# Expert gates spread in one pass, V tiles as stationary operand with tokens moving, and the gathered rows normalised inside the V pass

## The diff under test

The gates are spread in 40 groups, once, from U tile 84 on, with four matmuls of 128 columns each; the one-hot with the gate in it takes four fused VectorE instructions instead of two. U tiles 84 to 127 do not go into `W` but into four rotating buffers (`fresh`); their place in `W` is filled with ones, takes the gates, and is then multiplied by `fresh` (`blend`, 44 more VectorE instructions of 160 elements). The V pass has the V tile as stationary operand and 160 tokens of `W` moving, 16 matmuls a tile, so that its sums lie by feature and token. The sums over gathered rows begin in group 35 of 40, and their norm and turning stand inside the V pass, at tiles 122 and 125. Behind the V pass the norm of the 160 tokens is summed by matmuls with ones.

```diff
-    SCORES_AT, LISTS_AT, EXP_AT, HITS_AT = (12, 40), 82, (60, 80), (88, 4)
+    SCORES_AT, LISTS_AT, EXP_AT, HITS_AT = (12, 38), 78, (56, 75), 84
+    TURN_AT = (KEYS - 6, KEYS - 3)
+    LATE, GELU_AT, SUMS_AT = 84, HITS_AT + 34, 35
...
# ScalarE, U pass
-            fn(W[:, n, :], PS[:, n % 3, 0:ND], ACT.Gelu).then_inc(emptied[n % 3], 1)
+            if n == LATE:
+                a.wait_ge(lists_kept, 1)
+                fn(W[:, LATE:KEYS, :], ones[:, 0:1].unsqueeze(2).broadcast_to([P, KEYS - LATE, ND]),
+                   ACT.Copy).then_inc(ones_set, 1)
...
+            if n < LATE:
+                fn(W[:, n, :], PS[:, n % 3, 0:ND], ACT.Gelu).then_inc(emptied[n % 3], 1)
+            else:
+                if n >= LATE + 4:
+                    a.wait_ge(fresh_used, n - LATE - 3)
+                fn(fresh[:, n % 4, :], PS[:, n % 3, 0:ND], ACT.Gelu).then_inc(emptied[n % 3], 1)
...
# TensorE, gates
-                last = mm(PS[:, 5 + g % 2, 64 * q:64 * q + 64], hits2[g % 2][:, q, :], hits1[g % 2][:, q // 2, q % 2, :],
+                last = mm(PS[:, 6 + g % 2, P * q:P * (q + 1)], hits2[g % 2][:, q, :], hits1[g % 2][:, q, :],
                           start=True, stop=True)
...
# TensorE, V pass
-            for j in range(4):
-                mm(PS[:, j, :], W[:, n, 0:P], ring[:, r, 512 * j:512 * (j + 1)],
-                   start=(n == 0), stop=(n == KEYS - 1), skip_group_check=True)
-            for j in range(4):
-                last = mm(PS[32 * j:32 * j + 32, 4, :], W[:, n, P:ND], ring[:, r, 512 * j:512 * (j + 1)],
-                          start=(n == 0), stop=(n == KEYS - 1), skip_group_check=True)
+            for k in range(KC):
+                last = mm(PS[:, k // 3, ND * (k % 3):ND * (k % 3 + 1)], ring[:, r, P * k:P * (k + 1)], W[:, n, :],
+                          start=(n == 0 and k % 3 == 0), stop=(n == KEYS - 1), skip_group_check=True)
             last.then_inc(used[r], 1)
...
+            if n in TURN_AT:
+                part = TURN_AT.index(n)
+                if part:
+                    pe.wait_ge(half_kept, 1)
+                else:
+                    pe.wait_ge(spread_ready, 1)
+                for k in range(8):
+                    last = mm(PS[:, 6 + k // 4, P * (k % 4):P * (k % 4) + P],
+                              h2n[:, P * (8 * part + k):P * (8 * part + k + 1)], spread0, start=True, stop=True)
+                last.then_inc(fT_done, 1)
+        for part, (k0, k1) in enumerate(F_CHUNKS):
+            pe.wait_ge(fsq_ready, part + 1)
+            if not part:
+                pe.wait_ge(half_kept, 2)
+            for k in range(k0, k1):
+                last = mm(PS[:, 7, 0:ND], ones, fsq[:, k, :], start=(k == 0), stop=(k == KC - 1))
+        last.then_inc(ssq_done, 1)
...
# VectorE
+            for q in range(4):
+                last = v.tensor_scalar(hits1[b][:, q, :], iota, lists[:, 0, t0 + q:t0 + q + 1],
+                                       lists[:, 2, t0 + q:t0 + q + 1], ALU.is_equal, ALU.mult)
+            last.then_inc(hits_ready, 1)
...
+        def blend(n):
+            dve.wait_ge(emptied[n % 3], FILLS_U[n % 3] + n // 3 + 2)
+            dve.wait_ge(w_ready, n - LATE + 1 if n - LATE < GROUPS - 2 else GROUPS)
+            v.tensor_tensor(W[:, n, :], W[:, n, :], fresh[:, n % 4, :], ALU.mult).then_inc(fresh_used, 1)
...
+        kept_keys(LATE)
         for g in range(GROUPS):
             find_hits(g)
+            if g >= 2:
+                blend(LATE + g - 2)
+            if 99 + g < P:
+                expert_products(99 + g, 100 + g)
...
+            if g >= SUMS_AT:
+                expert_sums(g - SUMS_AT, g - SUMS_AT + 1)
...
             if g:
                 weigh(g - 1)
         weigh(GROUPS - 1)
+        for n in range(LATE + GROUPS - 2, KEYS):
+            blend(n)
+            expert_sums(GROUPS - SUMS_AT + n - (LATE + GROUPS - 2), GROUPS - SUMS_AT + n - (LATE + GROUPS - 2) + 1)
+        expert_sums(GROUPS - SUMS_AT + KEYS - (LATE + GROUPS - 2), P)
...
+        gain_chunks(9, 15)
...
+        own(gain_chunks(0, 9))
+        dve.wait_ge(fg_ready, 1)
+        norm(3, P, NT, 7)
+        for k0 in (0, 8):
+            part = fg[:, k0:k0 + 8, :]
+            own(v.tensor_tensor(part, part, rstd[:, P:NT].unsqueeze(1).broadcast_to([P, 8, ND]), ALU.mult))
+            v.tensor_tensor(xT[:, k0:k0 + 8, P:NT], xT[:, k0:k0 + 8, P:NT], part, ALU.add).then_inc(y_ready, 1)
```

More of the change, by code:

```diff
@@ L140, in build @@
     negtri, mask2 = cst[:, C_NTRI:C_NTRI + P], cst[:, C_MASK:C_MASK + 2 * P]
-    suffix, fold = cst[:, C_SUF:C_SUF + P], cst[:, C_FOLD:C_FOLD + P]
+    suffix = cst[:, C_SUF:C_SUF + P]
     negtri32 = cst[0:NS_TOK, C_NT32:C_NT32 + NS_TOK]
@@ L193, in build @@
     small = big[:, 18432:20480]
-    FREE_Q, FREE_SCR = 9728 // ND, 16384 // ND
+    FREE_Q = 9728 // ND
     h2n = vF[:, 0:D]
@@ L198, in build @@
     e1d, e2d, gate1, e1s, e2s = (cst[:, C_NTRI + n * P:C_NTRI + (n + 1) * P] for n in range(5))
+    fresh = cst[:, C_NTRI:C_NTRI + 4 * ND].rearrange("p (n t) -> p n t", n=4)
     v16 = small[:, 0:256].rearrange("p (k n) -> p k n", n=TOPK)
@@ L208, in build @@
     grec = mxs[:, 8:16]
-    fss = mxs[:, 16:19]
+    fss = mxs[:, 16:17]
     iota = cst[:, C_IOTA:C_IOTA + P]
     hits2 = [hT[:, 4 * n:4 * n + 4, 0:P] for n in range(2)]
-    hits1 = [hT[:, 8 + 2 * n:10 + 2 * n, 0:P].rearrange("p a (c i) -> p a c i", c=2) for n in range(2)]
-    spreads = [hT[:, n, P:2 * P] for n in range(3)]
-    fT = hT
+    hits1 = [hT[:, 8 + 4 * n:12 + 4 * n, 0:P] for n in range(2)]
+    spread0 = hT[:, 0, 0:P]
+    F_CHUNKS = ((0, 9), (9, KC))
+    fsq, fg = hT[:, :, P:NT], big[:, 0:KC * ND].rearrange("p (k t) -> p k t", t=ND)
     def sem(name):
@@ L241, in build @@
     vnT_done, vn_kept, pooled_ready, pmap_done = map(sem, ("vnT_done", "vn_kept", "pooled_ready", "pmap_done"))
-    sample_done, vnew_done, ognew_ready = map(sem, ("sample_done", "vnew_done", "ognew_ready"))
+    vnew_done, ognew_ready = sem("vnew_done"), sem("ognew_ready")
     a1_ready, hact_ready, zT_done, z_kept = map(sem, ("a1_ready", "hact_ready", "zT_done", "z_kept"))
@@ L249, in build @@
     sc_done, sc_read, gsub_ready, gexp_ready = map(sem, ("sc_done", "sc_read", "gsub_ready", "gexp_ready"))
-    uidx_ready, act_ready, gelu_ready, f_ready, fT_done, fT_kept, y_ready = map(sem, (
-        "uidx_ready", "act_ready", "gelu_ready", "f_ready", "fT_done", "fT_kept", "y_ready"))
+    uidx_ready, act_ready, gelu_ready, f_ready, fT_done, y_ready = map(sem, (
+        "uidx_ready", "act_ready", "gelu_ready", "f_ready", "fT_done", "y_ready"))
     gates_ready, lists_done, lists_kept, hits_ready, gw_done, w_ready = map(sem, (
         "gates_ready", "lists_done", "lists_kept", "hits_ready", "gw_done", "w_ready"))
-    sums_ready, folded, fvar_ready, froot_ready, spread_ready, fcopy_ready, quarter_ready = map(sem, (
-        "sums_ready", "folded", "fvar_ready", "froot_ready", "spread_ready", "fcopy_ready", "quarter_ready"))
+    ones_set, fresh_used = map(sem, ("ones_set", "fresh_used"))
+    sums_ready, fvar_ready, froot_ready, spread_ready, half_kept, fsq_ready, fg_ready = map(sem, (
+        "sums_ready", "fvar_ready", "froot_ready", "spread_ready", "half_kept", "fsq_ready", "fg_ready"))
     UNITS = 2 * HEADS
@@ L351, in _ @@
         stream_dense(peer_v.rearrange("(n p) d -> n p d", p=P), V0, KEYS)
-        for t, (c0, c1) in enumerate((TILE_COLS[1], TILE_COLS[2], TILE_COLS[0])):
+        for t, (k0, k1, c0, c1) in enumerate(((0, KC, 0, P), (0, 8, P, NT), (8, KC, P, NT))):
             sp.wait_ge(y_ready, t + 1)
-            sp.dma_start(y_out[:, :, c0:c1], xT[:, :, c0:c1]).then_inc(out_done, 16)
+            sp.dma_start(y_out[:, k0:k1, c0:c1], xT[:, k0:k1, c0:c1]).then_inc(out_done, 16)
         sp.wait_ge(kv_sent, 16)
@@ L572, in _ @@
                 a.wait_ge(sc_done, 6)
-            if n == FREE_SCR:
+            if n == LATE:
                 a.wait_ge(lists_kept, 1)
-            a.wait_ge(used[r], PEER.used0 + i + 1)
-            fn(W[:, n, :], PS[:, n % 3, 0:ND], ACT.Gelu).then_inc(emptied[n % 3], 1)
-        a.wait_ge(act_ready, 1)
-        fn(act, act, ACT.Gelu).then_inc(gelu_ready, 1)
+                fn(W[:, LATE:KEYS, :], ones[:, 0:1].unsqueeze(2).broadcast_to([P, KEYS - LATE, ND]),
+                   ACT.Copy).then_inc(ones_set, 1)
@@ new lines, in _ @@
+            if n == GELU_AT:
+                a.wait_ge(act_ready, 1)
+                fn(act, act, ACT.Gelu).then_inc(gelu_ready, 1)
+            a.wait_ge(used[r], PEER.used0 + i + 1)
+            if n < LATE:
[4 more added lines that the diff above has]
+                fn(fresh[:, n % 4, :], PS[:, n % 3, 0:ND], ACT.Gelu).then_inc(emptied[n % 3], 1)
@@ L581, in _ @@
+        r, i = dense_slot(V0 + 31)
+        a.wait_ge(used[r], PEER.used0 + i + 1)
+        a.wait_ge(f_ready, 1)
+        fn(big[:, 0:D], h2n, ACT.Square, accum_out=fss).then_inc(sums_ready, 1)
+        a.wait_ge(fvar_ready, 1)
+        fn(fss, fss, ACT.Sqrt).then_inc(froot_ready, 1)
```

(126 more changed lines are left out.)

## The program it belongs to

```python
def block(hb):
    q = (hb @ w_q).reshape(PEER_BLOCK, PEER_HEADS, 2, PEER_HALF)
    s = jnp.einsum('thcd,hckd->thck', q, sub_keys).astype(jnp.float32)
    s1, i1 = lax.top_k(s[:, :, 0], PEER_TOPK)
    s2, i2 = lax.top_k(s[:, :, 1], PEER_TOPK)
    ...
    gate = jax.nn.softmax(top, axis=-1)
    act = jax.nn.gelu(jnp.einsum('td,thkd->thk', hb, u_tab[eidx]).astype(jnp.float32), approximate=False)
    wts = (gate * act).astype(hb.dtype)
    return jnp.einsum('thk,thkd->td', wts, v_tab[eidx])
...
x = x + gt2 * _rmsnorm(f, g_post_ffn)
```

## Baseline

| what | value |
|---|---|
| time of the profiled execution | 2170.05 us |
| its span | 2168.3 us |
| PE busy | 2031.6 us (94%) |
| DVE busy | 1019.8 us (47%) |
| DMA moved | 784.93 MB, mean 362 GB/s |
| L1000, U pass, one matmul of 160 columns | 4096, mean 301 ns |
| L1016, V pass, 512 columns, 128 stationary | 1024, 471.7 us busy |
| L1019, V pass, 512 columns, 32 stationary | 1024, 136.4 us busy |
| L978, gate matmuls of 64 columns | 640, 84.2 us busy |
| L1388 DVE product with a gathered U row | 128, mean 2291 ns |
| L1399 DVE sum of a gathered V row | 128, mean 2350 ns |
| L1422 DVE gates into `W`, 256 elements | 80, mean 422 ns |
| L1407 DVE one-hots, 512 elements | 40 in the V pass, mean 685 ns |
| L1410 and L1414 DVE, 256 elements | 40 each in the V pass, mean 420 and 425 ns |
| L1512 DVE scaled identity, 128 elements | 3, 0.69 us together |

### Its profile

How to read it: one execution, slowest core, us unless ns; L and a number is a source line. 1 busy time by engine, 2 the same in 40 slices (tenths; PEclk the granted TensorE clock), 3 DMA queues, 4 the chain that set the end, 5 groups by cost and what they waited for, 6 DMA issues and landing times.

```text
span 2168.3 us, 27481 instructions
## 1 busy us (share of the span) xinstructions
PE 2031.6 (94%) x11623; PEld 1368.2 (63%) x11623; DVE 1019.8 (47%) x1686; ACT 144.4 (7%) x345; POOL 426.1 (20%) x391
## 2 busy tenths in 40 slices
PE   5799999898998999999999999999999999999995
PEld 0255577765775678989999899995444433333333
DVE  0302000111003579668888657634777644444445
ACT  1100000111101200000000100000000000000001
POOL 0000055244000124213233311100111211111110
PEclk7899999899999999999999999999999999999998
DMA  9989999679536799999999999967999999999995
GB/s 389 421 318 389 387 375 377 261 277 404 215 136 234 282 391 406 420 422 420 420 419 421 420 397 394 352 208 275 383 380 380 366 422 421 422 421 422 421 422 193
DMA packets 123123, 784.93 MB, mean 362 GB/s; under 512 B 15408, under 2 KB 19632, under 8 KB 36480
## 3 DMA queue, kind: packets, MB, share of 16 engines
q1 hardware_dynamic: 67568, 447.37, 52.4%
q0 software_dynamic: 55440, 335.86, 37.8%
HBM read 777.90 MB, written 5.28 MB: 361 GB/s over the span
## 4 chain that ended last, share of the span: by engine, by line
PE 60%; DMA 33%; DVE 4%; POOL 1%; issue 1%; ACT 0%; SPq 0%; DVEq 0%; POOLq 0%
PE PS L1000 17%; DMA ring<-peer_v,uidx 16%; PE PS L684 16%; DMA ring<-u_tiles 10%; PE PS L1016 7%; PE PS L881 6%; PE PS L978 3%; DMA ring<-w_ada 3%; PE PS L613 2%; DVE big L1399 2%; PE PS L1019 2%; DMA ring<-cache_k,pg_i 2%; DMA ring<-cache_v,pg_i 1%; POOL ring L378 1%; PE PS L704 1%
## 5 line engine op out<-in xcount | busy, mean ns | idle before, releaser
L1000 PE MATMUL PS<-hT,ring 128*128 128x160 f32 x4096 | 578.7, 301 | 21.1 <-DMA ring<-u_tiles 21.0
L1000 PEld LDWEIGHTS PS<-hT,ring 128*128 128x128 f32 x4096 | 559.2, 190 | 32.7 <-issue 32.4
L1016 PE MATMUL PS<-ring,big 128*128 128x512 f32 x1024 | 471.7, 603 | 21.2 <-DMA ring<-peer_v 20.8
L1399 DVE SCALAR_TENSOR_TENSOR big<-ring,big 128x2048 f32<-128x2048 f32 x128 | 300.7, 2350 | 216.1 <-DMA ring<-peer_v,uidx 215.6
L684 PE MATMUL PS<-hT,ring 128*128 128x288 f32 x1536 | 380.8, 408 | 0.7 <-DMA ring<-w_pq 0.7
L1016 PEld LDWEIGHTS PS<-ring,big 128*128 128x128 f32 x1024 | 184.2, 190 | 282.9 <-issue 197.3
L684 PEld LDWEIGHTS PS<-hT,ring 128*128 128x128 f32 x1536 | 289.1, 190 | 92.6 <-issue 15.7
L1388 DVE SCALAR_TENSOR_TENSOR ring<-ring,big 128x2048 f32<-128x2048 f32 x128 | 291.6, 2291 | 112.6 <-DMA ring<-peer_u,uidx 110.9
L391 POOL DMA_INDIRECT ring<-peer_u,uidx x128 | 178.3, 1393 | 659.6 <-DVE ring L1388 432.9
L391 POOL DMA_INDIRECT ring<-peer_v,uidx x128 | 124.6, 973 | 637.1 <-DVE big L1399 613.4
L1019 PE MATMUL PS<-ring,big 128*32 128x512 f32 x1024 | 136.4, 605 | 0.0
(11 more groups left out here) (257 smaller groups left out, 911.4 us busy)
## 6 DMA issues: line engine op xcount, KB each, us to landing
ring<-u_tiles SPq DMA_DIRECT2D x128, 1024.0 KB, 13.2
ring<-peer_v SPq DMA_DIRECT2D x128, 1024.0 KB, 14.9
ring<-w_ada SPq DMA_DIRECT2D x96, 1024.0 KB, 10.7
ring<-w_in SPq DMA_DIRECT2D x32, 1024.0 KB, 8.2
ring<-w_out SPq DMA_DIRECT2D x16, 1024.0 KB, 6.2
ring<-w_pq SPq DMA_DIRECT2D x16, 1024.0 KB, 9.2
xT<-x_t SPq DMA_DIRECT2D x1, 2304.0 KB, 27.2
kv_out<-big SPq DMA_DIRECT2D x1, 2304.0 KB, 13.1
```

What stands on the lines that cost most here:

```text
L1000: last = mm(PS[:, bank, 0:ND], ring[:, r, P * k:P * (k + 1)], hT[:, k, P:NT], start=(k == 0), stop=(k == KC - 1))
L1016: mm(PS[:, j, :], W[:, n, 0:P], ring[:, r, 512 * j:512 * (j + 1)], start=(n == 0), stop=(n == KEYS - 1), skip_group_check=True)
L1399: v.scalar_tensor_tensor(h2n, ring[:, r, :], act[:, n:n + 1], h2n, ALU.mult, ALU.add).then_inc(used[r], 1)
```

## A guess before measuring

The prediction took transfers to bound the kernel from the U pass on, except at the seam. U pass to 1485 us, gathers to 2052, V pass to 2100, plus a 24 us close gave 2124 us, between 2103 and 2152.

## Measured

Run time went down by 1.5%.

The changed kernel took 2139.22 us (median of four runs, 2134.67 to 2145.74), the kernel before 2172.93 us beside it (2164.71 to 2183.98). The ratio is 0.9849, 95% interval 0.9814 to 0.9883: 33.7 us or 1.5% faster, less than the 45 us forecast and inside the range given. The profiled execution took 2145.74 us, its span is 2144.0 us.

What follows compares the result with a forecast made beforehand.

Steps and rivals of the forecast that it cites:

- The kernel is bound by transfers from the U pass on, except at the seam: From the U pass on, two streams of 1 MB pieces, dense and gathered, set the pace, 419 GB/s late in the V pass.
- the seam: 1400 to 1480 us, end of the U pass: PE always busy, DMA 203 GB/s, gathered sums held until 40 gate groups finish.
- The seam is the one stage off DMA's limit, and early sums fill it: Sums of gathered V rows begin about eight tiles before the U pass ends, so some ten are done at the V pass.
- PE is no longer the limit, a pair of pieces takes 4.97 us: In the V pass a tile takes PE 4.43 us, 567 us in all, beside 4.97 us a pair of pieces.
- The U pass ends 5 us later, since a gate group costs more: In the U pass a group of four matmuls costs 0.96 instead of 0.84 us; the pass ends near 1485 us.
- 114 gathers are left when the V pass starts, 567 us, and ten dense tiles behind them: V pass: gathers run to 2052 us, then dense tiles at 4.43 us and 4 us of turning; it ends near 2100 us.
- The closing stage takes 24 us: Behind the V pass, squares, sums with ones, root, two passes and the store cost about 24 us, an estimate; before, 29 us.
- VectorE might hold up a gate group and cost 65 us: In the 40 groups, waits between engines could make a group 7 us, the early sums gain nothing, and the time 2190 us.

## Afterwards

### Why the forecast held, and what it had wrong

The main cause. In the kernel before, 40 V tiles carried a gate group each. Such a tile took 5.52 us, for PE and for the gathered sums alike, since VectorE did one sum a group. Both streams of transfers were held to that pace, and DMA moved 378 GB/s (1520 to 1720 us) where it can move 421. In that stretch no sum waited for its row and PE waited for no tile; without the gates the sums waited 108.4 us for rows, so that DMA was the limit. With the gates of the V pass left out and nothing else changed, DMA moved 421 GB/s there, the V pass ended 22.5 us earlier, and the kernel took 2149.22 us against 2169.95 us, ratio 0.9902. These 20.7 us are the larger part of the changed kernel's 33.7 us. Most of the rest is a shorter closing stage: from the last V matmul to the end of the span 18.0 us instead of 33.9 us. The turning placed inside the V pass shortens it by 7.5 us and lengthens the pass by 3.0 us, net 4.5 us in the profiled executions and 5.5 us by the medians, which alone would not be clear of noise. The other 8.4 us of the shorter stage go with the 160 tokens' sums, which already lie by feature and token and need no turning; that these are the cause is read from the code and was not run alone, and the same stage also sums their norm by matmuls and stores in another order. In the profiled pair 18.5 us were gained up to the end of the V pass and 15.9 us behind it, 34.4 us together.

The forecast time held without the main cause. Its sum rebuilt each stage of the changed kernel, whose V tiles carry no gates, and so took the gain in without naming it; the errors in its terms were of both signs and partly cancelled.

Step by step:

- *The kernel is bound by transfers from the U pass on, except at the seam.* Half right. DMA moves 421 GB/s in most of the V pass and 203 at the seam. In the U tiles with gates ahead of the seam PE was busy 139.2 of 140 us and DMA moved 390 GB/s, and the change leaves that as it is (389). The exception that made the gain was missed, the 40 V tiles with gates at 378 GB/s: 200 us x (1 - 378/421) = 20 us of transfers that were not made, which is the size of the gain that leaving them out gave.
- *The seam is the one stage off DMA's limit, and early sums fill it.* It is filled, but that is not where the time comes from. Early sums put into the kernel before filled the seam as forecast (318 instead of 203 GB/s from 1400 to 1480 us) and gave 0.9985, interval 0.9958 to 1.0011. The last gathered sum came 39.6 us earlier, and the V pass, on which the closing stage waits, only 2.6 us. While both streams have work they take turns, one piece each in 4.97 us; a stream that ends early leaves the other to its engine. In the changed kernel the early sums are worth 24.6 us only because PE waits for the gathered tile at V tile 122 (22.7 us in one wait without them). With that wait moved behind the pass, late sums cost 3.9 us, which is not clear of noise.
- *PE is no longer the limit, a pair of pieces takes 4.97 us.* Right. 44 us of PE work added to 40 V tiles of the changed kernel cost 8.7 us (7.7 us in the profiled executions).
- *The U pass ends 5 us later, since a gate group costs more.* It didn't: from its first result to the first V matmul it took 630.2 us before and 630.3 us after, and a tile with gates still takes 5.24 us. Four matmuls of 128 columns cost 0.89 us there, not the 0.96 worked out from sixteen matmuls behind the V pass.
- *114 gathers are left when the V pass starts, 567 us, and ten dense tiles behind them.* The mechanism is right, the size is off, and this term made most of the miss. Ten sums were done, as forecast, but 118 were left at 4.97 us each, which makes 586 us from 1490.5 us on: four gathers on their way had been counted as done. Eleven tiles and the turnings ended 50 us behind the last sum, where 48 were forecast. The V pass took 635.5 us where 615 were forecast.
- *The closing stage takes 24 us.* It took 18.0 us. Against the 2124 us of the sum the profiled span of 2144.0 us is made of 20 us more in the V pass, 5 us less in the U pass, 6 us less here, and 10 us by which this execution entered the U pass late, in code that the change leaves alone. It was the slowest of four; their median, 2139.22 us, is 15 us above the forecast.
- *VectorE might hold up a gate group and cost 65 us.* It had room. A group with a product in it kept VectorE 4.76 us (5.24 us from one to the next, 0.48 us of them idle) and one with a sum 4.81 us, within PE's 5.24 us, and PE was busy all of 1400 to 1480 us.

The Trainium skill, DMA: Bandwidth & Descriptors, under Queues, rings and completion order, says that each DMA engine goes round the queues that have work, a packet at a time. The trace agrees as to equal shares: from 1520 to 1720 us of the changed kernel 39.9 dense tiles (1276 instructions of 32 a tile) and 40 gathered rows were used, though PE could have taken a tile in 4.4 us. Both streams also have four slots of the ring each, which could even them out by itself, and no run separates the two. The same page, under Where 436 GB/s comes from, gives 435 GB/s as the ceiling of the paths into SBUF; the best stretches here show 422.

What stays open: the new form of the V tile was not run alone. It takes 4.37 us for PE against 4.63 us, and what it can bring inside the pass is bounded by the tiles that run at PE's pace, eleven times 0.26 us, 3 us by this estimate. Its larger effect, that the sums need no turning, was read from the length of the closing stage: 25.5 us with the gathered tile's turning behind the pass, 32.6 us in the kernel before without the gates of the V pass. Nor did any run keep these gates and free the gathered sums from their order. Nearest comes the changed kernel with 44 us of PE work added: PE was busy all the time, the sums ran on their own, and DMA stayed at 421 GB/s.

### What to carry to other kernels

Where two streams share DMA, write down when each of them ends and what waits for it, and add up the idle time of DMA over the whole stretch. A hole that one stream fills comes back at the end if the other then runs at its engine's pace. Look for stages in which one loop holds both streams below DMA's limit, even when every engine seems busy: here 20 us lay there, at a DMA share of 0.99. The sign to look for is that neither engine ever waits for DMA. Moving a consumer into the pass pays only if what it waits for is ready in time: here the place brought about 5 us, and a late input cost 24.6.

### What the runs showed of the hardware that was not expected

A DMA share of 0.99 is not full rate. In the V tiles with gates the share was 0.99 and the rate 378 to 381 GB/s, without them 1.01 and 421 GB/s, with the same pieces of 1 MB. A tenth of the bandwidth was missing where the share shows two hundredths, so the rate has to be read beside the share.
